# Expert weights of a pair, loaded expert by expert within each matrix

### Which function is being tuned?

```python
def expert_block(args):
    xb, e = args
    gt = jnp.minimum(xb @ w_g[e] + b_g[e], SWIGLU_LIMIT)
    up = jnp.clip(xb @ w_u[e] + b_u[e], -SWIGLU_LIMIT, SWIGLU_LIMIT)
    act = (up + 1.0) * (gt * jax.nn.sigmoid(SWIGLU_ALPHA * gt))
    return act @ w_d[e] + b_d[e]
```

### Which lines change?

In `load_pair` the call of `load` is replaced by three nested loops. `load` issues, for each half of a matrix (`g`), the unit of expert 0 and then that of expert 1. The new loops issue, for each matrix (`m`), both units of expert 0 and then both units of expert 1. The slot of each unit, its semaphores and the wait ahead of it (`freed(p, j + 2)`) stay the same, so the second unit of expert 0 is issued, with its wait, ahead of the first unit of expert 1. Nothing else is changed.

```diff
                     e = sp.snap(pair * 2 + j % 2)
                     return expert_rows(w[0, e], ROWS * (j % (2 * QUARTERS) // 2), rows)
 
-                load(n * 2 + i, i, src)
+                for m in range(0, CPP, 2 * QUARTERS):
+                    for e in range(2):
+                        for g in (0, 4):
+                            fill_unit(n * 2 + i, i, m + g + e, src)
 
             def load_last():
```

### What did one profiled run look like?

The page is one execution under the profiler, slowest core; times in us unless marked ns, Lnnn a source line. Parts: engine busy times, 40 slices in busy tenths (PEclk is TensorE's granted clock), DMA queues, the critical chain, the costliest instruction groups (busy, mean ns, idle before and its releaser), DMA issues.

```text
span 1053.3 us, 12058 instructions
## 1 busy us (share of the span) xinstructions
PE 981.3 (93%) x4948; PEld 424.5 (40%) x4948; DVE 249.6 (24%) x490; ACT 106.4 (10%) x165; POOL 16.1 (2%) x25
## 2 busy tenths in 40 slices
PE   9999999999999899898989898898989898988997
PEld 8675534343434243434334242424333242434332
DVE  1564432222212112212122111212121121222111
ACT  2432310001000100001000100000000100000002
POOL 1000010100000000000000000000000000000000
PEclk9999999999999999999999999999999999999999
DMA  9972799999999999999999999999999999999993
GB/s 316 404 309 94 279 354 423 415 430 425 428 428 427 428 428 429 429 428 428 429 429 428 428 428 428 429 429 428 428 430 429 428 429 429 428 428 427 421 418 143
DMA packets 45934, 421.19 MB, mean 400 GB/s; under 512 B 7249, under 2 KB 10193, under 8 KB 19154
## 3 DMA queue, kind: packets, MB, share of 16 engines
q1 hardware_dynamic: 39664, 413.94, 93.8%
q10 hardware_dynamic: 6242, 6.85, 2.1%
HBM read 419.73 MB, written 1.05 MB: 399 GB/s over the span
## 4 chain that ended last, share of the span: by engine, by line
PE 65%; DMA 32%; ACT 1%; issue 1%; SPq 0%; DVE 0%; ACTq 0%
PE bank L593 64%; DMA ring<-in_w_up 32%; ACT work L549 1%; PE bank L963 1%; DMA x<-in_x 0%; SPq L316 0%; PE bank L952 0%; DVE work L1035 0%; ACT work L440 0%; ACT work L582 0%; PE bank L607 0%; PE bank L735 0%; ACT work L585 0%; DVE work L1318 0%; DVE x L1167 0%
## 5 line engine op out<-in xcount | busy, mean ns | idle before, releaser
L593 PE MATMUL bank<-ring,work 128*64 128x512 f32 (+1 forms) x3202 | 749.2, 604 | 60.3 <-DMA ring<-in_w_up 44.5
L593 PEld LDWEIGHTS bank<-ring,work 128*64 128x64 f32 (+1 forms) x3202 | 256.7, 141 | 518.3 <-issue 518.0
L593 PE MATMUL bank<-work 128*32 128x32 f32 (+4 forms) x624 | 79.2, 301 | 2.3 <-POOL work L404 1.8
L1296 DVE TENSOR_SCALAR work<-bank 128x512 f32<-128x512 f32 x32 | 22.1, 692 | 207.8 <-PE bank L593 207.8
L1325 DVE COPY work<-bank 128x512 f32<-128x512 f32 x15 | 10.4, 692 | 237.2 <-PE bank L593 237.2
L593 PEld LDWEIGHTS bank<-work,hn 128*128 128x128 f32 x512 | 58.8, 192 | 12.8 <-issue 12.6
L593 PE MATMUL bank<-work,hn 128*128 128x128 f32 x512 | 62.6, 279 | 0.1
L593 PEld LDWEIGHTS bank<-work 128*32 128x32 f32 (+3 forms) x624 | 38.6, 140 | 45.8 <-issue 43.3
L1312 DVE TENSOR_SCALAR work<-bank 128x512 f32<-128x512 f32 x32 | 22.1, 692 | 98.3 <-PE bank L593 98.2
L1331 DVE TENSOR_TENSOR x<-bank,x 128x512 f32<-128x512 f32 x60 | 41.5, 692 | 11.1 <-PE bank L593 11.0
L593 PE MATMUL bank<-work,ring 128*128 128x256 f32 x192 | 42.2, 381 | 0.0
(11 more groups left out here) (138 smaller groups left out, 242.5 us busy)
## 6 DMA issues: line engine op xcount, KB each, us to landing
ring<-in_w_gate SPq DMA_DIRECT2D x58, 2048.0 KB, 26.9
ring<-in_w_up SPq DMA_DIRECT2D x56, 2048.0 KB, 26.4
ring<-in_w_down SPq DMA_DIRECT2D x52, 2048.0 KB, 26.9
ring<-in_w_down SPq DMA_DIRECT2D x18, 1024.0 KB, 8.1
ring<-in_w_up SPq DMA_DIRECT2D x14, 1024.0 KB, 11.6
ring<-in_w_gate SPq DMA_DIRECT2D x11, 1024.0 KB, 11.1
ring<-in_w_in SPq DMA_DIRECT2D x4, 2048.0 KB, 21.6
ring<-in_w_out SPq DMA_DIRECT2D x2, 2048.0 KB, 21.4
```

Of the source, the lines that this page charges most:

```text
L593: return pe.matmul(o, l, r, start=first, stop=last)
L1296: dve.tensor_scalar(by_row(gt, h), in_rows(bank[h][:]), LIMIT, None, ALU.min)\
```

### How fast was the old version?

| | before |
|---|---|
| median of 3 runs | 1056.25 us (1055.96 to 1058.18) |
| profiled execution | 1055.1 us, span 1053.3 us |
| TensorE matmul busy | 981.3 us, 93% |
| VectorE busy | 249.6 us, 24% |
| ScalarE busy | 106.4 us, 10% |
| moved by DMA | 421.19 MB, mean 400 GB/s over the span |
| chain that ended last | PE 65%, DMA 32% |
| unit of `in_w_gate`, issue to landing | 26.9 us median |

### What did the forecast say?

The prediction took transfers to bound the loop, with TensorE close behind. No byte or matmul was removed and the engines stayed full, so the changes summed to 0 within half a microsecond: 1056.3 us, range 1054.5 to 1059.0.

### Faster or slower?

The edit hardly moved the run time (+0.29%).

The kernel took 1059.11 us after the change, the median of 20 runs (1058.37 to 1061.74), against 1056.18 us for 20 runs of the kernel before (1054.57 to 1058.18). The ratio is 1.0029, with a 95% interval of 1.0023 to 1.0036: about 3 us slower. That is small, but the interval leaves out 1.

What follows compares the result with a forecast made beforehand.

Steps and rivals of the forecast that it cites:

- the loop is bound by transfers: In the loop: transfers bind, with TensorE close behind; a pair's 12 units take 58.8 us, TensorE's own cycle 54.3 us.
- the three waits for weights per pair merge into one ahead of the up product: In each pair: waits of 1.36, 2.61 and 0.64 us should become one of about 4.5 us.
- the later reading: In the loop: TensorE frees its slots some 5 us later; three of four units are issued only when the second half is read.
- the margin: Held up units are issued at about 576 us, the first due to move at 588.6; other matrices have 13 to 14 us.
- So the engines stay full: In the transfer queue: held units are issued before their turn to move, so the DMA engines never run empty.
- the final stretch of TensorE's work starts when it did: At the end: pair 14 and the last load in the old order, so TensorE's last stretch starts at an unchanged time.
- TensorE's slack of 4.5 us per pair: Before pair 14 and the last: TensorE has 4.5 us per pair to catch up.
- The strongest counter-case: In the 12 changed pairs: lower clock after longer waits, or a shorter queue, loses 1 us each, 1068 us; slower 0.12.
- a shorter queue that moves less: In the changed pairs: the alternative to the low clock for losing 1 us per pair, 1068 us; slower 0.12.

### Why was the prediction wrong?

The forecast was 1056.3 us, no change, with a range of 1054.5 to 1059.0. The kernel took 1059.11 us against 1056.18, ratio 1.0029 (1.0023 to 1.0036).

**The cause.** The kernel lost about 3 us because its transfer queue ran empty near the start. The new order makes the first unit of expert 1 wait, in SyncE's in-order queue, behind the second unit of expert 0, whose ring slots TensorE frees a half product later. At pair 2, the first pair in the new order, only one unit of 2 MB was issued at 207 us where two were before; the next followed at 214.4 us. The transfer queue ran out at 214 us, and from 210 to 220 us the engines moved 328 GB/s instead of 428, which is 2.3 us of transfer. The up matrices of the same pair added about half a microsecond (410 instead of 430 GB/s from 230 to 240 us). From there on the transfers run without a gap through the loop (428 GB/s from 300 to 900 us), and TensorE catches up with them and then waits for them (from 356 us on in the kernel before), so the loss stayed: the last awaited up weights landed 2.92 us late. With pair 2 alone in the new order the kernel took 1059.36 us (1.0028 of before); with pair 2 alone in the old order, and eleven pairs changed, it took 1056.54 (1.0004).

The bytes moved from 200 to 300 us, in one profiled execution of each kernel, go with the measured times:

| kernel | GB/s, 200 to 300 us | transfer missing, us | time, ratio to before |
|---|---|---|---|
| before | 426 | | |
| the whole change | 415 | 2.6 | 1.0029 (1.0023 to 1.0036) |
| pair 2 old, pairs 3 to 13 new | 425 | 0.2 | 1.0004 (0.9995 to 1.0013) |
| gate of pair 2 new | 418 | 1.9 | 1.0017 (1.0008 to 1.0026) |
| old order, gate of pair 2 held to 214.3 us | 418 | 1.9 | 1.0016 (1.0006 to 1.0027) |
| down of pair 2 new | 422 | 0.9 | 1.0005 (0.9996 to 1.0014) |
| all of pair 2 new | 412 | 3.3 | 1.0028 (1.0018 to 1.0039) |
| old order, gate of pair 2 held to 226.4 us | 365 | 14.3 | 1.0138 (1.0122 to 1.0153) |

The third column is (426 - rate) x 100 / 428. From 300 to 900 us every one of them moves 428 GB/s.

**What held.** That the loop is bound by transfers and keeps its period: 58.73 us per pair before and after. That the three waits for weights per pair merge into one ahead of the up product: predicted 4.5 us, seen 3.6 to 5.3 us, 4.61 at the pair used for the sum, where the first up half began at 542.70 us (predicted 539.6; the difference is the 2.9 us from the start, and 0.2). That the later reading does no harm in steady state: the run with pairs 3 to 13 changed and pair 2 in the old order shows it, with the same waits. At the middle pair the margin came out as worked out, too: the first held unit of up was issued at 579.0 us and the unit ahead of it landed at 591.5, 12.5 us later, where 12.6 were worked out.

**The step that failed** is "So the engines stay full": that the DMA engines never run out of work although three of four units are issued later. The prediction said this because held units are issued 12 to 14 us before it is their turn to move. These margins were worked out at one pair in the middle of the run, where TensorE waits for weights and the queue is deep, and were then applied to all 12 changed pairs. At pair 2 it is the other way round: TensorE is behind, the ring is full, and the queue holds only what TensorE has just freed. There the unit issued at 207.03 us landed at 217.0, and the units behind it were issued from 214.4 us on: a margin of 2.6 us by the landing, and none by the bytes, as only 82 GB/s were left from 214 to 215 us. The waits of the kernel before tell the two states apart: it has no wait for weights between 150 and 356 us.

**That the final stretch of TensorE's work starts when it did** fell with that: it began at 970.73 us, not 967.81. TensorE's slack of 4.5 us per pair can make up a late TensorE, not a late transfer. With the units in the old order, and the gate units of pair 2 behind the first held back to 226.4 us, 12 us longer than the new order does, the kernel took 1069.98 us, 13.9 us over before, with 14.3 us of transfer missing. So the lost transfer time passes into the total one to one, within the interval (12.9 to 16.2 us).

**The strongest counter-case** named the right side for the wrong reason, a microsecond per pair by a clock that stays low, 1068 us in all. The clock did fall further: halves of the up product took as long as 10.07 us against 8.78, and the mean granted clock was 0.971 to 0.978 in the runs after, 0.986 in the profile before; that is a mean between the two levels of 1.2 and 2.4 GHz. In the loop these cycles were taken out of waits, as the period of 58.73 us shows. Behind the last wait for weights they are not: in the profile of the whole change the last 80 matmuls took 1.7 us longer, at a lower clock, and with only pair 2 in the old order the 64 matmuls behind the last awaited landing took 12.55 us against 10.86. The median of that last kernel, 0.4 us over before (at most 1.4), leaves room for a small cost of this kind. The other half of that case, a shorter queue that moves less, came true only as a queue that is empty, at gate and at up of pair 2.

**The order of the bytes is not the cause.** With every unit in the old order and only the same wait added at the gate matrices of pair 2 the ratio was 1.0016 (1.0006 to 1.0027); with those matrices reordered, 1.0017 (1.0008 to 1.0026).

The Trainium skill, in "DMA: Bandwidth & Descriptors", section "Anatomy of one DMA — SWDGE (gpsimd) path", says that the DMA engines don't wait on semaphores: a wait happens on the issuing sequencer, before dispatch, and the engines only consume their queues. The loads here are issued by SyncE, and the trace agrees: with the gate units of pair 2 held back to 226.4 us no transfer started from 216 to 227 us, although the slots of the first held unit were free at 207.8 us, when the kernel before issues it. The Trainium skill also advises, on the same page in "Rules for kernel authors", to issue a DMA early, compute, and wait for it late. The new order issues one unit in four later than its slots allow, the one at gate of pair 2 at 215.0 us instead of 207.8.

What stays open: the sizes within pair 2. Gate of pair 2 alone brought 1.8 us (0.8 to 2.7) and all of pair 2 3.0 us (1.9 to 4.1), intervals that overlap. The traces with all of pair 2 changed have a second hole at the up matrices, of 0.5 us and 1.0 us, but up alone was not run. Down alone has a hole of 0.9 us, and yet none when gate and up are changed too (429 GB/s from 250 to 260 us in the kernel after). Nor does pair 3 lose anything that can be measured. That each hole brings the transfers behind TensorE and so fills the queue is a guess that no run tests.

### What carries over to other kernels?

When loads are issued in order from one queue, each behind a wait for its own buffer, order them by when the buffers come free; a load whose buffer is free early must not stand behind one whose buffer is free late. Check the queue's margin not only in steady state but where the kernel turns from bound by compute to bound by transfers: here the queue was thin there, and an empty microsecond of transfer was a microsecond at the end. A longer wait of the engine that isn't the bottleneck, even with a lower clock, cost nothing that could be told from zero here (0.4 us, at most 1.4, for eleven pairs). A profiled execution can lie 2 us from the median of its kernel, so a difference of 3 us is judged by the medians, and by the bytes moved in the stretch in question.

### What did the runs show of the hardware?

A unit's landing overstates how long the queue keeps the engines busy. With the gate units of pair 2 held back to 226.4 us, the unit issued at 206.96 us landed 9.8 us later, at 216.7, but the rate was 311 GB/s at 212 to 213 us and 115 at 214 to 215, and none started between 216 and 227. The engines run dry unevenly: the first of the 16 signalled its part of this unit at 213.8 us, the last 2.9 us later. The hole therefore began earlier than the margin by landing said. The loss of the down matrices of pair 2 was sized with this margin and a start time of 4.9 us, at 1.4 us; 0.5 us were measured, with a hole of 0.9.

How far the engines end a unit apart differs between executions of kernels that move the same bytes at the same rate: 2.4 us in the profile before, 2.6 with the whole change, and 4.4 and 4.5 in the two kernels with pair 2 in the old order and with the down matrices of pair 2 in the new (medians over the loop's units). In those two the last awaited weights landed 2.2 and 2.6 us later than before, with 0.2 and 0.9 us of transfer missing.

From an empty queue the next bytes come about 1 us after the issue: with the same long hold SyncE issued at 226.42 us, and the first packets start at about 227.4. With the whole change it is 214.40 and 215.4 us, and these first packets of 16 KB took 1.0 to 1.7 us each, against 0.6 in the stream ahead of them. The busy time and the issues of the kernel with the long hold around it:

```profile
226.00:227.00 1.00, 1.00 (x10) 0.31 (x8) 0.00 (x0) 0.00 (x0) 0.00 (x0) 1.00 0.00 0
227.00:228.00 1.00, 1.00 (x11) 0.34 (x6) 0.00 (x0) 0.00 (x0) 0.00 (x0) 1.00 1.15 213
...
226.42 1.28 SPq L316 DMA_DIRECT2D ring<-in_w_gate  x3
```
